# One decoder layer on one core: sample tokens in columns of their own, and a new order in the expert pairs

### What does this kernel compute?

```python
def layer_tail(x, mixed, mem_k, mem_v, w_out, ln1_g, ln1_b, w_mem_q, w_mem_o, ln2_g, ln2_b, ...):
    x = layer_norm(DEEPNORM_ALPHA * x + mixed @ w_out, ln1_g, ln1_b)
    x = layer_norm(DEEPNORM_ALPHA * x + memory_attention(x, mem_k, mem_v, w_mem_q, w_mem_o), ln2_g, ln2_b)
    x = layer_norm(DEEPNORM_ALPHA * x + moe_ffn(x, w_router, b_router, w_gate_up, b_gate_up, w_down, b_down),
                   ln3_g, ln3_b)
    return x
# mixed: short gated convolution and 12-head dilated attention of one input projection (1024 -> 3072);
# the prompt attends to itself, each sample token to its own 1024 cached positions
# memory_attention: 4 heads of 256 over 256 memory tokens (computed for the prompt, cached for samples)
# moe_ffn: 32 experts, top 4 of each token; per expert
#   g, u = x @ w_gate_up + b;  act = (min(u..) + 1) * g * sigmoid(1.702 g);  y = act @ w_down + b
```

### What does the change do?

`wout` and `wmo` now multiply the 256 prompt columns only. The 8 sample tokens get 16 matmuls of their own per projection (`sample_dense`, token rows out), a product with a selection matrix that sums the four lanes and turns them back (`sample_columns`), and a norm in columns on VectorE with two small products by a matrix of 1/1024. The pieces of the sample attention (`scores_turned`, `sample_probs`, `sample_values`, `sample_values_turned`) are called between the quarters of `wout` and `wmo`. The ring slots of `wout` and `wmo` are free only after `sample_dense`. Four of the eight sample value blocks of the memory stage are loaded behind `wmo`. In an expert pair both gate/up products come first, with PSUM banks 0, 1 and 6, 7, the scatter lies between their pieces, and both down products follow; the weights stream in that order.

```diff
-ROWB = (4, 6, 0)
+ROWB = (4, 0)
-KEYS_FIRST = 5
+KEYS_FIRST = 2
-    s += [("mv", b) for b in range(NS)] + [("wmo", i) for i in range(4)]
+    s += [("mv", b) for b in range(4)] + [("wmo", i) for i in range(4)] + [("mv", b) for b in range(4, NS)]
...
+            elif what in ("wout", "wmo"):
+                eng.wait_ge(s_sd, 1 if what == "wout" else 2)
...
+        def item_of(m):
+            two, q = 2 * (m // (2 * PER_EXPERT)), m % (2 * PER_EXPERT)
+            return (two + q // 8, q % 8) if q < 16 else (two + (q - 16) // 4, 8 + (q - 16) % 4)
...
 # VectorE, norm k of the sample columns
+                for half in range(2):
+                    nc.vector.tensor_copy(part_s[:, 512 * half:512 * half + 512], ps[:, 6 + half, :]).then_inc(
+                        s_part, 1)
+                    if half == 0:
+                        scale_of(k, 1, 1, True)
+                dve.wait_ge(s_pk, k + 1)
+                link(nc.vector.scalar_tensor_tensor(x_s, x_s, ALPHA,
+                                                    ps[:, 6, 0:DC * NS].rearrange("p (c n) -> p c n", c=DC),
+                                                    ALU.mult, ALU.add))
+                nc.vector.tensor_reduce(sums_s[:, 0, :], x_s.rearrange("p c n -> p n c"), AX.X, ALU.add).then_inc(
+                    s_sx, 1)
+                scaled_out(1)
+                dve.wait_ge(s_sm, k + 1)
+                link(nc.vector.tensor_tensor(x_s, x_s, tokens(ps[:, 6, 64:64 + NS]), ALU.subtract))
+                link(nc.vector.tensor_tensor(squares_s, x_s, x_s, ALU.mult))
+                nc.vector.tensor_reduce(sums_s[:, 1, :], squares_s.rearrange("p c n -> p n c"), AX.X,
+                                        ALU.add).then_inc(s_sx2, 1)
+                scaled_out(3)
+                dve.wait_ge(s_sv, k + 1)
+                nc.vector.tensor_scalar(sums_s[:, 0, :], ps[:, 6, 72:72 + NS], EPS, None, ALU.add).then_inc(s_sve, 1)
+                scaled_out(5)
+                dve.wait_ge(s_svq, k + 1)
+                link(nc.vector.reciprocal(sums_s[:, 0, :], sums_s[:, 0, :]))
+                link(nc.vector.tensor_tensor(x_s, x_s, tokens(sums_s[:, 0, :]), ALU.mult))
+                link(nc.vector.tensor_tensor(x_s, x_s, channels(gcol[k]), ALU.mult))
+                nc.vector.tensor_tensor(x_s, x_s, channels(bcol[k]), ALU.add).then_inc(s_xs, 1)
+                scaled_out(7)
...
 # TensorE
-            sample_attention(0, H, "wv", AW)
-            pe.wait_ge(s_sat_out, 2 * H)
-            for i in range(4):
-                dense_half("wout", i, columns(mixT))
+            memory_keys(0)
+            out_columns = columns(mixT, NP_)
+            dense_half("wout", 0, out_columns)
+            memory_keys(4)
+            scores_turned(0, H)
+            dense_half("wout", 1, out_columns)
+            sample_probs(0, H)
+            sample_values(0, H, "wv", AW)
+            dense_half("wout", 2, out_columns)
+            sample_values_turned(0, AW)
+            dense_half("wout", 3, out_columns)
+
+            def sample_dense(k, what):
+                pe.wait_ge(s_sat_out, 2 * H + 2 * DC * k)
+                for i in range(4):
+                    w = quarters((what, i))
+                    for j in range(4):
+                        ins = mm(ps[32 * j:32 * j + 32, 6 + i // 2, :], mixT[:, 4 * (i % 2) + j, SROWS:SROWS + 32],
+                                 w[:, j, :], start=(i % 2 == 0), stop=(i % 2 == 1), skip_group_check=True)
+                ins.then_inc(s_sd, 1)
+
+            def sample_columns(k):
+                pe.wait_ge(s_part, 2 * k + 2)
+                pe.wait_ge(s_pick, 1)
+                for c in range(DC):
+                    ins = mm(ps[:, 6, NS * c:NS * c + NS], part_s[:, P * c:P * c + P], pick_s, start=True, stop=True)
+                ins.then_inc(s_pk, 1)
...
 # memory stage; dense_half(..., behind) calls a function behind its j-th tile
+                if j == MH + 1:
+                    pe.wait_ge(s_av_out, H + 2)
+                    dense_half("wmo", 0, out_columns)
...
+            dense_half("wmo", 1, out_columns, {1: lambda: scores_turned(1, MH), 3: after_scores})
+            dense_half("wmo", 2, out_columns, {0: after_probs})
+            dense_half("wmo", 3, out_columns, {0: lambda: sample_values_turned(1, D)})
             layer_norm(1)
...
 # experts: in gate_up, with a = 0 for the first and 1 for the second of the pair
+                    if a == 0 and c >= 1:
+                        scatter(it, c - 1)
+                    if a == 1 and c == 0:
+                        scatter(it, DC - 1)
+                    if a == 1 and c == 1:
+                        turn_gates(it)
+                    if a == 1 and c == 5:
+                        pe.wait_ge(e_act, 2 * it + 2)
+                        turn_act()
...
-                gate_up(r, 2 * j)
-                scatter()
-                turn_act()
-                down(r, 2 * j)
-                gate_up(r, 2 * j + 1)
-                gather()
-                turn_act()
-                down(r, 2 * j + 1)
+                gate_up(r, 2 * j, it)
+                gate_up(r, 2 * j + 1, it)
+                down(r, 2 * j)
+                turn_act()
+                gather()
+                down(r, 2 * j + 1)
```

More of the change, by code:

```diff
@@ L352, in decoder_layer @@
         s_kr2 = sem("s_kr2")
+        s_sd = sem("s_sd")
+        s_part = sem("s_part")
+        s_pk = sem("s_pk")
+        s_sx = sem("s_sx")
+        s_sm = sem("s_sm")
+        s_sx2 = sem("s_sx2")
+        s_sv = sem("s_sv")
+        s_sve = sem("s_sve")
+        s_svq = sem("s_svq")
+        s_xs = sem("s_xs")
+        s_mw = sem("s_mw")
         s_mqs = sem("s_mqs")
@@ L492, in reader_done @@
                 eng.wait_ge(s_sav, i // 4 + 1 + (2 if what == "mv" else 0))
+        def item_of(m):
+            two, q = 2 * (m // (2 * PER_EXPERT)), m % (2 * PER_EXPERT)
+            return (two + q // 8, q % 8) if q < 16 else (two + (q - 16) // 4, 8 + (q - 16) % 4)
+        ITEM_AT = {item_of(m): m for m in range(ROUND)}
         def expert_slot(m):
@@ L586, in item_read @@
             def item_read(k0, m):
-                k, i = k0 + m // PER_EXPERT, m % PER_EXPERT
+                k, i = item_of(m)
+                k += k0
                 if i < 7:
@@ L916, in pair @@
                     nc.scalar.activation(sg_, g2, ACT.Sigmoid, scale=1.702).then_inc(e_sig, 1)
[L917 to L920, removed]
                     act.wait_ge(e_at, 2 * it + (a + 2))
                     nc.scalar.copy(actT, ps[:, 2, :].rearrange("p (q n) -> p q n", q=4)).then_inc(e_at_out, 1)
+                if not last:
+                    act.wait_ge(e_gx, it + 2)
+                    nc.scalar.copy(xTe, ps[:, 6:8, :].rearrange("p b (c n) -> p (b c) n", n=P)).then_inc(e_gx_out, 1)
                 act.wait_ge(e_dn, 2 * it + 2)
@@ L1138, in sample_softmax, with sample_turned @@
                 nc.vector.tensor_scalar(es[0:n, 0:w], es[0:n, 0:w], ssm[0:n, 4:5], None, ALU.mult).then_inc(s_spn, 1)
+            def sample_turned(k, heads):
+                n = NS * heads
                 link(nc.vector.memset(pts, 0.0))
@@ L1198, in layer_norm @@
                 stats_of(k, 1, 1, ROWB[1], lambda: scale_of(k, 0, 0, True))
-                stats_of(k, 2, 2, ROWB[2], lambda: scale_of(k, 1, 1, True))
-                scale_of(k, 2, 2, True)
-                for c in range(1, DC, 2):
+                dve.wait_ge(s_sd, k + 1)
+                if k == 1:
+                    dve.wait_ge(s_qscr, 32)
+                for half in range(2):
[3 more added lines that the diff above has]
+                        scale_of(k, 1, 1, True)
@@ L1220, in last_layer_norm, with memory_keys @@
                                                        g3[0:n, 1, :], ALU.mult, ALU.add).then_inc(s_yo, 1)
+            def memory_keys(c0):
+                for c in range(c0, c0 + 4):
+                    dve.wait_ge(s_mkT, c + 1)
+                    nc.vector.tensor_copy(memkT[:, c, :], ps[:, 4 + c % 4, 0:MT]).then_inc(s_mkT_out, 1)
+            memory_keys(0)
             dve.wait_ge(s_kr, NS)
@@ L1256, in _ @@
                     mem_head_max(h + 1)
-                if h > H:
-                    key_scores(KEYS_IN_TURN[KEYS_FIRST + h - H - 1])
+                key_scores(KEYS_IN_TURN[KEYS_FIRST + h - H])
+            for b in KEYS_IN_TURN[KEYS_FIRST + MH:]:
+                key_scores(b)
+            residual(48, 0, 2)
             sample_softmax(1, MH)
+            residual(48, 2, 4)
+            sample_turned(1, MH)
             sample_pick(1)
-            residual(48)
+            residual(48, 4, 8)
             layer_norm(1)
@@ L1493, in dense_half @@
                         ins.then_inc(s_dn, 1)
-                if i % 2 == 0:
-                    ins.then_inc(s_half, 1)
+                    if i % 2 == 0 and j == count - 1:
+                        ins.then_inc(s_half, 1)
+                    if behind and j in behind:
+                        behind[j]()
```

(71 more changed lines are left out.)

134 lines of the change are left out of this document (66 added, 68 removed).

### What does the profiler show before the change?

How to read it: one execution, slowest core, us unless ns; L and a number is a source line. 1 busy time by engine, 2 the same in 40 slices (tenths; PEclk the granted TensorE clock), 3 DMA queues, 4 the chain that set the end, 5 groups by cost and what they waited for, 6 DMA issues and landing times.

```text
span 1361.6 us, 16905 instructions
## 1 busy us (share of the span) xinstructions
PE 1213.2 (89%) x6528; PEld 614.3 (45%) x6528; DVE 370.0 (27%) x910; ACT 204.2 (15%) x337; POOL 39.0 (3%) x62
## 2 busy tenths in 40 slices
PE   7998998898968998989899898998989889898986
PEld 6994445675743343433343333343333334333332
DVE  3646532254252122020221202122020212202024
ACT  3442220213130101101010110101101010110001
POOL 2201000010010000000000000000000000000001
PEclk8998998999989999999999999999999999999999
DMA  9984776169919999999999999999999999999993
GB/s 324 247 269 158 215 253 227 63 254 406 417 66 365 418 418 416 417 417 418 418 419 417 418 417 417 418 418 419 417 418 417 417 417 418 419 418 417 417 416 131
DMA packets 103205, 485.10 MB, mean 356 GB/s; under 512 B 8864, under 2 KB 9204, under 8 KB 69792
## 3 DMA queue, kind: packets, MB, share of 16 engines
q1 hardware_dynamic: 99296, 469.47, 87.0%
q0 software_dynamic: 3872, 15.12, 3.4%
HBM read 479.40 MB, written 5.17 MB: 356 GB/s over the span
## 4 chain that ended last, share of the span: by engine, by line
PE 65%; SPq 17%; DVE 7%; DMA 4%; issue 4%; ACT 2%; DVEq 0%; ACTq 0%
PE ps L1820 23%; PE ps L1842 11%; PE ps L1491 11%; SPq L584 9%; SPq L580 8%; PE ps L1522 5%; PE ps L1852 4%; DMA ring<-in_w_gate_up_dram 4%; PE ps L1792 2%; PE ps L1652 1%; DVE arena L1394 1%; ACT arena L922 1%; DVE arena L1379 1%; DVE arena L1179 1%; DVE arena L1383 1%
## 5 line engine op out<-in xcount | busy, mean ns | idle before, releaser
L1820 PE MATMUL ps<-ring,arena 128*64 128x512 f32 x1536 | 339.2, 594 | 9.9 <-DMA ring<-in_w_gate_up_dram 9.9
L1377 DVE TENSOR_SCALAR arena<-ps 128x512 f32<-128x512 f32 x32 | 22.2, 694 | 701.4 <-PE ps L1820 701.4
L1820 PEld LDWEIGHTS ps<-ring,arena 128*64 128x64 f32 x1536 | 110.8, 137 | 223.4 <-issue 190.1
L1842 PE MATMUL ps<-ring,arena 128*64 128x512 f32 x768 | 170.1, 596 | 23.9 <-ACT arena L922 23.9
L1852 PE MATMUL ps<-arena 128*128 128x264 f32 x256 | 92.1, 506 | 35.0 <-DVE arena L1394 33.6
L1842 PEld LDWEIGHTS ps<-ring,arena 128*64 128x64 f32 x768 | 54.2, 137 | 124.3 <-issue 114.4
L916 ACT ACTIVATE arena<-arena 128x512 f32<-128x512 f32 x32 | 20.2, 632 | 576.1 <-DVE arena L1377 576.1
L1491 PE MATMUL ps<-arena,ring 128*128 128x264 f32 (+1 forms) x384 | 87.6, 389 | 4.4 <-DVE arena L1161 3.7
L1852 PEld LDWEIGHTS ps<-arena 128*128 128x128 f32 x256 | 53.4, 241 | 78.6 <-DVE arena L1394 59.9
L1820 PE MATMUL ps<-late,arena 128*64 128x512 f32 x384 | 85.4, 593 | 0.3 <-DMA late<-in_w_gate_up_dram 0.3
L1491 PEld LDWEIGHTS ps<-arena,ring 128*128 128x128 f32 x384 | 73.6, 192 | 18.9 <-DVE arena L1161 3.9
(11 more groups left out here) (282 smaller groups left out, 979.2 us busy)
## 6 DMA issues: line engine op xcount, KB each, us to landing
ring<-in_w_gate_up_dram SPq DMA_DIRECT2D x192, 1024.0 KB, 19.6
ring<-in_w_down_dram SPq DMA_DIRECT2D x96, 1024.0 KB, 23.9
late<-in_w_gate_up_dram SPq DMA_DIRECT2D x48, 1024.0 KB, 19.2
late<-in_w_down_dram SPq DMA_DIRECT2D x24, 1024.0 KB, 22.8
arena<-in_w_gate_up_dram SPq DMA_DIRECT2D x16, 1024.0 KB, 19.2
ring<-in_w_in_dram SPq DMA_DIRECT2D x12, 1024.0 KB, 17.5
ring<-in_cache_mem_k_dram SPq DMA_DIRECT2D x8, 1024.0 KB, 5.1
ring<-in_cache_mem_v_dram SPq DMA_DIRECT2D x8, 1024.0 KB, 12.5
```

The source lines that it names most:

```text
L1377: nc.vector.tensor_scalar(g2, ps[:, 0, :], 7.0, None, ALU.min).then_inc(e_g2, 1)
L1820: ins = mm(ps[64 * j:64 * j + 64, gu, :], x, w[:, D * gu + 512 * j:D * gu + 512 * j + 512], start=(c < 0), stop=(c == 7), skip_group_check ...
L1842: ins = mm(ps[64 * j:64 * j + 64, 4 + half, :], x, w[:, kk, 512 * half:512 * half + 512], start=(m == 0), stop=(m == 7), skip_group_check= ...
```

### How fast was the old version?

| what | value |
|---|---|
| time, median of 3 runs | 1364.59 us (1364.25 to 1365.44) |
| the profiled execution: time, span | 1363.42 us, 1361.6 us |
| TensorE busy (matmul), weight load | 1213.2 us (89%), 614.3 us (45%) |
| VectorE, ScalarE, GpSimd busy | 370.0, 204.2, 39.0 us |
| DMA | 485.10 MB, mean 356 GB/s over the span |
| chain that ended last | TensorE 65%, the SyncE DMA queue 17%, VectorE 7%, DMA 4% |
| L1820 gate/up with ring weights | 1536 records, 339.2 us busy, 9.9 us idle before them by DMA |
| L1842 down with ring weights | 768 records, 170.1 us busy, 23.9 us idle by ScalarE |
| L1852 scatter | 256 records, 92.1 us busy, 33.6 us idle by VectorE |

### Did it help?

The edit saved 1.1% of the run time.

The changed kernel takes 1348.51 us (median of 4 runs, 1347.83 to 1350.86) against 1364.65 us before: ratio 0.9885, 95% interval 0.9869 to 0.9901, that is 16.1 us less. Its profiled execution was the slowest of the four (1350.86 us, span 1349.1 us), and that of before (1363.42 us) 1.2 us faster than its median, so the two traces show only 12.5 us of it.

A forecast was written before the change was run, and what follows sets the result against it. The prediction took the weight stream to bound the kernel from the experts' start to the end. Its terms, -7 - 7 + 6 - 4 = -12 us, gave 1352.5 us, range 1345 to 1361.

The forecast's parts named there:

- the 8 us forecast: Start of the experts: 7 us off before the output projection, 7 off the memory stage, 6 added by norms; 8 us earlier.
- The end moves with the moment at which the first expert slots are freed: Experts to the end: bound by the weight stream, so the end moves one for one with TensorE freeing the first slots.
- Output projection: 7 us: Before the output projection: projection work fills waits of the sample tokens' attention, 199.00 to 222.52 us; 7 us off.
- Memory stage: 7 us: Memory stage: the memory projection fills latency, prompt heads are overlapped and 8 columns fewer; another 7 us off.
- the 14 us in which only sample tokens moved: Memory stage, 321.96 to 335.90 us: about half is latency that the memory projection now fills.
- The norms: plus 3 us each: Both norms: lose the 8-row tile, gain 16 matmuls and some 14 small VectorE steps, partly hidden; 6 us more together.
- The experts' first dip: 4 us, the tail unchanged: Expert loop: 16 slots freed in one run remove the 425 to 442 us dip, worth 4 us; tail keeps its length.
- The step on the tail: End of the experts: the last items are the same, so the tail keeps its length.
- The strongest way to slower: Held projection weights delay memory keys, values and first expert slots, norms' small steps cost 8 us each: 1368 us; slower 0.07.

The follow-up runs named there:

- the early part alone: The changed kernel with the experts' order of before, so only projections and norms changed: 1356.26 us, ratio 0.9933 to the kernel before.
- the pairs alone: The kernel before with only the new order of expert pairs (gate/up, gate/up, down, down), projections and norms as before: 1358.20 us, ratio 0.9945.
- the filling undone alone: The changed kernel with the sample tokens' attention run to its end before the first quarter of the output projection, as before: 1355.03 us, ratio 0.9921.

### Why was the prediction right, and where its parts were not?

The forecast was 1352.5 us (1345 to 1361); the measured time is 1348.51 us, down from 1364.65 us. **The main cause has two parts. The new work order ahead of the experts starts them earlier: alone it gave 1356.26 us, 8.5 us less. The new order inside the expert pairs takes the first gap out of the weight stream and lets TensorE end closer behind the last weight: alone it gave 1358.20 us, 6.6 us less.** Together 15.1 of 16.1 us.

That the start of the experts came out near the 8 us forecast (8.5 us by the times with the early part alone, 9.2 us in its profile) is in part luck: the output projection gave 4.7 us more than the 7 us taken for it, the memory stage 4.0 us less (5.6 us less in the changed kernel's profile).

*The end moves with the moment at which the first expert slots are freed.* Right. Either order streams at 418 GB/s from 544 to 1100 us. Between the first expert product and the last down product lie 942.7 us before and 943.9 us with the early part alone, which started them 9.2 us earlier and ended 8.0 us earlier; 936.5 us in the changed kernel and 936.35 us with the pairs alone, although that one started them 3.1 us later than before. The Trainium skill, "DMA: Bandwidth & Descriptors", section "Where 436 GB/s comes from", gives 435 GB/s as the ceiling of the SBUF ports; the 418 GB/s of this trace lies 4% below it.

*Output projection: 7 us.* Right in kind and too small. From the first key transpose to the end of the projection the profiles show 54.5 us before and 42.8 us after. With the filling undone alone (1355.03 us, 6.5 us slower than the change) it was 48.1 us. So 5.3 us came from filling (1.5 us of them because the sample values' product then ran at the full granted clock, in 8.9 instead of 10.4 us), 2.9 us from 256 columns instead of 264, which this step left out, and 3.5 us, by the traces, because the prompt's product no longer waits for the sample rows' small copies, which the forecast did not see.

*Memory stage: 7 us.* Here a step failed. It counted the 14 us in which only sample tokens moved and assumed the heads in front unchanged. The stage went from 65.4 us to 64.0 us in the changed kernel's profile and to 62.4 us in that of the early part alone, whose code is the same there: 3.0 us, of which a fall of the granted clock between the heads took 1.6 us back in the former. The change also moved VectorE's eight memory key scores: two ahead of the heads instead of five, four between them instead of three, two behind. Each takes about 2.8 us of VectorE (eight steps of 0.34 us on the chain), and each head's softmax stands behind one. With five in front again the stretch from the queries' end to the projection, 21.9 us with the early part alone, fell to 19.3 us, the whole stage to 59.2 us, which is 6.2 us less than before, and the kernel took 1345.07 us. So the 7 us were nearly there to be had, and moving the key scores, which the diff showed and the forecast did not price, cost 3.2 us of them.

*The norms: plus 3 us each.* The sum came out, by luck: only 2.6 of the 6 us lie where the forecast put them. The norms themselves grew by 1.9 and 0.7 us. The rest is TensorE's granted clock, 0.5 from about 252 us, which is its 1.2 GHz level. The 32 records of the sample queries then took 5.98 us instead of 3.64 and the router product 5.33 instead of 3.73: 3.9 us more, 6.5 us in all (5.8 us in the profile of the early part alone). Stretches of the first norm after:

```profile
250.00:252.00 2.00, 2.00 (x16) 2.00 (x16) 0.32 (x2) 0.06 (x2) 0.00 (x0) 0.75 1.03 416
252.00:254.00 2.00, 2.00 (x10) 1.53 (x9) 1.72 (x6) 1.53 (x3) 0.00 (x0) 0.50 1.04 424
254.00:256.00 2.00, 1.31 (x6) 0.91 (x6) 1.66 (x8) 0.79 (x3) 0.00 (x0) 0.50 1.02 420
```

and of before, where idle products stood between the transposes, one of the first norm and one of the second:

```profile
264.00:266.00 2.00, 1.30 (x12) 0.87 (x15) 1.11 (x2) 0.84 (x2) 0.00 (x0) 1.00 0.00 0
...
372.00:374.00 2.00, 2.00 (x13) 2.00 (x12) 0.30 (x2) 1.41 (x3) 0.00 (x0) 0.60 1.06 438
```

In the second norm the clock fell before as well, only early enough to be back for the router product. In the kernel with the new pair order alone, whose norms are those of before, it fell later, and the router product took longer than in any other profile (its chain of 362:410 us):

```profile
378.16 6.61 PE ps L1764 x16
```

So the slower sample queries go with the new norm: they took 3.64 us in both profiles with the old norm, and 5.14 to 5.98 us in all five with the new one and without idle products at its end. The slower router product cannot be put down to the new norm.

The Trainium skill, "TensorE: Matmul & The Clock Gate", Part 1, has the clock gated to 1.2 or 2.4 GHz by how busy the engine has been; the two levels are what these rows show. With idle products in the norms' last waits both products were back at 3.57 and 3.69 us, but the norms took 3.3 us longer and the time was 1348.50 us: nothing gained.

*The experts' first dip: 4 us, the tail unchanged.* The dip was right: from 425 to 442 us the stream moved 317 GB/s before, 422 after, and with the pairs alone it is gone too, while with the early part alone it is back. The step on the tail failed: TensorE trailed the end of the weights by 9.6 us before and by 6.7 us after, 2.9 of the 6.2 us by which the experts became shorter. It goes with the order of the pairs: 6.6 us with the pairs alone, 10.8 us with the early part alone. In the old order TensorE waited within the loop for ScalarE and VectorE (23.9 and 33.6 us in all); with the new one, alone or not, it waits for weights instead. That these waits made the tail longer is read from the traces; the scatter's place and the order of the products were not tried apart.

*The strongest way to slower*, that projection weights held in the ring delay the memory keys, values and first expert weights, did not happen. VectorE waited 7.9 us for the memory stage's data, against 8.1 us before, and the expert slots were full 7 us before the first expert product at 396.38 us:

```profile
386.00:390.00 4.00, 0.34 (x4) 0.37 (x5) 3.80 (x11) 1.78 (x3) 1.17 (x1) 0.50 0.73 303
390.00:394.00 4.00, 4.00 (x41) 4.00 (x39) 2.37 (x6) 0.00 (x0) 0.00 (x0) 0.50 0.02 6
```

Open in part: the profiles differ by 12.5 us and the medians by 16.1 us. The profile of before is 1.2 us faster than its median, that of the changed kernel some 2.4 us slower. The latter fits the 2.8 us by which it started the experts later than the kernel with the early part alone, 2.2 us of them where the granted clock fell between the memory heads. Why the clock fell there in two of five profiles, and whether the changed kernel's faster runs kept it, is not shown.

### What carries over to other kernels?

When a weight stream bounds the last stage, look for three things: when its first slot is freed, where it thins out afterwards, and how far behind the last weight the last product ends. Here the start gave 8.5 us and the other two together 6.6 us, and they added up. A stage gains from filling only if the work that is moved to make room is priced too: key scores moved in between the heads, 2.8 us each, cost 3.2 us of the 7 us hoped for. Wide work that must wait for a few small rows can be parted from them: that let the projection fill the waits and, by the traces, saved another 3.5 us, while the rows' own products and norms cost some 6 us; parting alone was not tried. And before a difference of 2 us between two profiles is put down to an edit, look for a third profile with the same code in that stretch.

### What did the runs show of the hardware?

- Idle products did not hold the clock in these norms. With them TensorE's busy column read 4.00 of 4 us from 250 to 254 us, and the granted clock was 0.66 there and 0.50 in the next 4 us. What had come before was a busy column of 3.62 of 4 us.
- The same code can be granted another clock in another execution. Between the memory heads it was 0.78 and 0.80 in two stretches of 4 us in one profile and 1.00 in the same places of another. The stretch from the memory queries to the next projection took 24.1 us in two profiles and 21.9 to 22.1 us in three.
- A product of 8 columns against 128 x 128 float32 weights is not cheap: eight of them, 16 records, took 1.97 us, 123 ns a record, with 192 ns for the weight load of one. The Trainium skill, "TensorE: Matmul & The Clock Gate", section "Back-to-back issue gap", says that load and product together set the spacing; the trace agrees: the 16 loads were busy for 1.9 of the 1.97 us.
- The sample rows' 16 products of 512 columns (32 records in four groups of 32 output rows) took 3.62 us, 113 ns a record. Of the last down product, with as many columns and two groups of 64 output rows, 32 records took 7.04 us, 220 ns a record. A record lasts 592 ns (median) from start to end in both cases, so products in more groups overlap more.
